# All subtractions of the expert up weights on VectorE instead of one in eight on GpSimd

**Profile.** The page is one execution under the profiler, slowest core; times in us unless marked ns, Lnnn a source line. Parts: engine busy times, 40 slices in busy tenths (PEclk is TensorE's granted clock), DMA queues, the critical chain, the costliest instruction groups (busy, mean ns, idle before and its releaser), DMA issues. The chain is left out here.

```text
span 1026.8 us, 16388 instructions
## 1 busy us (share of the span) xinstructions
PE 974.3 (95%) x5084; PEld 780.2 (76%) x5084; DVE 749.7 (73%) x1320; ACT 579.5 (56%) x896; POOL 422.1 (41%) x375
## 2 busy tenths in 40 slices
PE   8999999999999899998987998899999999999996
PEld 7778877778766676787767888678887777877784
DVE  4677888769854353456685756499898898998888
ACT  4555655445333533243533532488887787887885
POOL 5154453223200000013242321466777667776674
PEclk9999999999999899999998999999999999999998
DMA  9877677766845216326343321988888888888883
GB/s 313 288 251 260 215 259 242 264 217 227 276 134 184 98 61 227 122 95 189 111 135 112 122 85 50 337 336 317 349 318 336 330 312 327 344 315 342 325 331 140
DMA packets 79430, 238.58 MB, mean 232 GB/s; under 512 B 12876, under 2 KB 19077, under 8 KB 66066
## 3 DMA queue, kind: packets, MB, share of 16 engines
q1 hardware_dynamic: 66146, 196.60, 52.7%
q0 software_dynamic: 12656, 40.91, 11.7%
q10 hardware_dynamic: 576, 0.41, 0.1%
HBM read 235.58 MB, written 2.16 MB: 232 GB/s over the span
## 5 line engine op out<-in xcount | busy, mean ns | idle before, releaser
L1913 PE MATMUL bank<-w_hi,a_hi 128*128 128x512 f32 (+2 forms) x512 | 205.3, 401 | 10.1 <-DVE w_lo L1331 4.5
L1913 PE MATMUL bank<-w_hi,a_lo 128*128 128x512 f32 (+2 forms) x512 | 196.5, 384 | 0.0
L1913 PE MATMUL bank<-w_lo,a_hi 128*128 128x512 f32 (+2 forms) x512 | 196.2, 383 | 0.0
L1331 DVE TENSOR_TENSOR w_lo<-ring,w_hi 128x1024 fp32r<-128x1024 f32 (+2 forms) x132 | 152.7, 1182 | 50.0 <-ACT w_hi L1014 45.8
L1014 ACT ACTIVATE w_hi<-ring 128x1024 fp32r<-128x1024 f32 (+2 forms) x140 | 141.0, 1023 | 73.9 <-PE bank L1913 70.1
L1726 DVE TENSOR_TENSOR up_lo<-raw_weights,up_hi 128x1024 fp32r<-128x1024 f32 x120 | 146.3, 1255 | 0.0
L1179 ACT ACTIVATE up_hi<-raw_weights 128x1024 fp32r<-128x1024 f32 x136 | 136.0, 1054 | 0.0
L1913 PEld LDWEIGHTS bank<-w_hi,a_hi 128*128 128x128 f32 x512 | 96.3, 188 | 39.4 <-issue 17.7
L807 POOL TENSOR_SCALAR mean_squares<-mean_squares 128x8 f32<-128x8 f32 (+2 forms) x32 | 10.3, 323 | 281.6 <-ACT logits L967 201.9
L1913 PEld LDWEIGHTS bank<-w_hi,a_lo 128*128 128x128 f32 x512 | 96.2, 188 | 19.8
L1913 PEld LDWEIGHTS bank<-w_lo,a_hi 128*128 128x128 f32 x512 | 96.4, 188 | 18.2 <-issue 1.4
(11 more groups left out here) (284 smaller groups left out, 1926.9 us busy)
## 6 DMA issues: line engine op xcount, KB each, us to landing
raw_weights<-in_w_dram SPq DMA_DIRECT2D x102, 1024.0 KB, 7.0
ring<-in_w_in_dram SPq DMA_DIRECT2D x58, 1024.0 KB, 5.8
merged<-in_w_ada_dram POOLq DMA_DIRECT2D x96, 256.0 KB, 4.3
ring<-in_w_out_dram SPq DMA_DIRECT2D x8, 1024.0 KB, 6.1
ring<-in_w_branch_dram SPq DMA_DIRECT2D x6, 1024.0 KB, 4.9
bias<-rel_rows SPq DMA_DIRECT2D x40, 128.0 KB, 5.1
ring<-in_ws_dram SPq DMA_DIRECT2D x2, 1024.0 KB, 4.8
merged<-in_x_dram SPq DMA_DIRECT2D x2, 512.0 KB, 5.1
```

The lines of the kernel that those rows point to most:

```text
L1331: dve.tensor_tensor(w_parts[1][:, 2 * p:2 * p + 2, 0:w], view(JOB[it[1:3]], kind)[:, 2 * p:2 * p + 2, :], w_parts[0][:, 2 * p:2 * p + 2, 0 ...
L1913: mm = pe.matmul(ps[:, 0:wide], a_parts[za][:, k, t * P:(t + 1) * P], w_parts[zw][:, k, 0:wide], start=start, stop=stop)
```

**Starting point.**

- median of 3 runs: 1029.1 us (1026.54 to 1029.26)
- the profiled execution: 1028.71 us, span 1026.8 us
- PE busy: 974.3 us (95%)
- DVE (VectorE) busy: 749.7 us (73%)
- ACT (ScalarE) busy: 579.5 us (56%)
- POOL (GpSimd) busy: 422.1 us (41%)
- up_lo on DVE, L1726: x120, 146.3 us, mean 1255 ns
- up_lo on POOL, L929: x16, 43.6 us, mean 2723 ns
- window 750 to 800 us, in the expert loop: PE 48.88, DVE 44.25, ACT 38.94, POOL 35.68 us busy of 50; 344 GB/s; PEclk 1.00

**Task.**

```python
def swiglu(x, w1, w3, w2):
    return (jax.nn.silu(x @ w1) * (x @ w3)) @ w2

def moe(h, w_router, router_bias, w1, w3, w2, ws1, ws3, ws2):
    ...
    def expert_block(args):
        e, toks, gs = args
        xb = t[toks]
        return swiglu(xb, w1[e], w3[e], w2[e]) * gs[:, None]
```

**Patch.** The subtraction of piece (0,0) for whole blocks, done by GpSimd during the half block before, is removed there and VectorE does it, ahead of its other three pieces. The semaphore up_lo now counts eight pieces for a pair of blocks instead of seven, pool_lo goes, and the waits of TensorE and of the loads follow.

```diff
@@ sync engine, loads of expert weights @@
-                        sp.wait_ge(S("up_lo"), 14 * m + {0: -3, 1: 1, 2: 4, 3: 8}[r])
+                        sp.wait_ge(S("up_lo"), 16 * m + 4 * r - 4)
                         sp.sem_inc(S("begun"), 1)
-                        if r % 2 == 0:
-                            sp.wait_ge(S("pool_lo"), 2 * m + r // 2 - 1)
-                            sp.sem_inc(S("begun"), 1)
@@ GpSimd @@
-            def rest_of_up_weights(i, r):
-
-                gp.wait_ge(S("up_hi"), 4 * i + 1)
-                gp.sem_inc(S("begun"), 1)
-                gp.tensor_tensor(up_lo[:, r % 2, 0:KT // 2, 0, :], raw_up(raw[:, 1 - r % 2, :], 0, 0),
-                                 up_hi[:, r % 2, 0:KT // 2, 0, :].bitcast(F32), ALU.subtract).then_inc(S("pool_lo"), 1)
-
...
                     with gp.If(n_work > i):
-                        if r % 2:
-                            rest_of_up_weights(i + 1, (r + 1) % BODY)
                         make_pick(i + 3, (r + 3) % BODY, m4 + 1 + (r + 3) // BODY)
@@ VectorE, expert_block, half block @@
                 rest_of_whole_rows(pair(1), 1)
-                for kh, m in PIECES_OF_UP[1:]:
+                for kh, m in PIECES_OF_UP:
                     rest_of_up_weights(i + 1, nxt, kh, m)
                 for hf in range(2):
                     rest_of_y(i, r, hf)
@@ TensorE, expert_block @@
-                        pe.wait_ge(S("up_lo"), 7 * pair(0) + (6 if half else 2) + k // 2)
-                    if k == 0 and not half and not (isinstance(i, int) and i == 0):
-                        pe.wait_ge(S("pool_lo"), pair(0))
+                        pe.wait_ge(S("up_lo"), 8 * pair(0) + (6 if half else 2) + k // 2)
```

More of the change, by code:

```diff
@@ L769, in _ @@
                     else:
-                        sp.wait_ge(S("up_lo"), {2: 4, 3: 8}[r])
+                        sp.wait_ge(S("up_lo"), 4 * r - 4)
                         e = load_up(r, r)
```

**Effect.** Run time went up by 1.2%.

The changed kernel takes 1039.98 us (median, 1039.41 to 1040.66) against 1028.47 us before in the same comparison: 11.5 us more, ratio 1.012 with a 95% interval of 1.0103 to 1.0136. The profiled execution took 1039.81 us with a span of 1037.9 us, 11.1 us more than before. The granted clock is 0.99 in both.

What follows compares the result with a forecast made beforehand. The prediction took TensorE to bound the expert loop; sixteen stalls of 0.7 us, 11 us, less up to 3.9 us of gather waits, gave +7 us, so 1036 us, range 1030.5 to 1041.

Steps and rivals of the forecast that it cites:

- the first stall: At the half block's up product, piece (0,1) comes at 810.29 plus about 0.1 us, needed at 809.70: about 0.7 us.
- TensorE is the limit of the expert loop: In the expert loop TensorE idled only for a gather, 3.9 us in all; every other engine waits for it.
- relief of GpSimd buys nothing: In the expert loop, freeing GpSimd gains nothing by itself; the question is whether VectorE's longer list reaches TensorE.
- The last two pieces: Up weights in the half block: ready by 812.75, needed at the product's fifth step at about 813.1; nothing added.
- The gather waits of 3.9 us: TensorE's waits in the window: gathers land no later while TensorE arrives later, taking back up to 3.9 us.
- The multiply that makes hT: Moves from 816.61 to about 817.8, its transpose from 818.00 to about 818.6; just fits.
- The sum: Over the expert loop: 16 x 0.7 = 11 us, less up to 3.9 us of gather waits, gives +7 us.
- The other way out: Without GpSimd's 2.72 us subtraction, gathers land sooner, taking back 3.9 us, stall hidden: about 1025 us; faster given 0.06.

**Why the prediction was right in its direction and missed a term.**

The measured outcome, 11.5 us slower, has one main cause: in the half block VectorE now makes four pieces where it made three, and the new one stands in front of the one that TensorE waits for next. TensorE, which had waited for hardly anything but a gather, loses 0.88 us in each pair of blocks against an undisturbed pair: 0.54 us where it waits for the low part of the up weights, and 0.39 us around the transposes of hT (the hidden values), less 0.05 us elsewhere. With the same subtraction moved ahead into an idle 1.6 us of VectorE the kernel took 1031.2 us instead of 1040.0; with GpSimd's subtraction kept and the same work merely repeated on VectorE it took 1037.5 us.

The prediction said 1036 us, between 1030.5 and 1041, and the time, 1040.0 us, is inside. The direction, the place and the first stall were foreseen; a second stall was not. Point by point:

- TensorE is the limit of the expert loop, and relief of GpSimd buys nothing. Right. With GpSimd's subtraction left out and nothing put in its place the kernel took 1031.3 us, 2.3 us more than before; it bought nothing and even cost a little, which was not foreseen.
- The second piece, (0,1), would be late by 0.7 us in each of sixteen pairs. Right in place and mechanism, a little too large: the delay is 0.54 us. The first two pieces take 2.35 us together in the changed kernel, not 2.47 us, since the mean of 1.23 us had been read from a row of three whose last piece is the longest; and the product begins 0.06 us behind the piece, where 0.1 us had been put for the signal. The last two pieces were in time, as said: the product's fifth step began at 840.18, 0.5 us behind the last piece. (That step began at 812.58 in the pair read before, so with 0.7 us more it is 813.3 and not 813.1; nothing hangs on it.)
- The gather waits of 3.9 us would be swallowed by the later TensorE. Right: from 690 to 1020 us the changed kernel has none. One of 1.2 us appeared at the start of the loop, which no run isolates.
- The multiply that makes hT would slip by 1.2 us and just fit behind a TensorE that is late as well. Here the prediction failed: it put this hand-over at nothing. It read the slack from one pair, in which hT was finished 0.75 us ahead of the weight loads of its transposes. But in that pair TensorE had just stood 0.81 us at a gather; in pairs without such a wait hT was finished 0.04 to 0.13 us ahead, mostly 0.05 us. (In its own terms, too, the step does not hold: if the gather wait swallows the 0.7 us, TensorE is not late at the transposes of that pair.) In the changed kernel hT is 0.96 us later in the pair and TensorE only 0.46 us, so the weight loads wait 0.5 us, 15 times, 7.9 us in all, of which 0.39 us per pair reaches the pair's length. With one down-weight subtraction taken from in front of hT and put behind it, the kernel took 1035.8 us, 4.2 us less.
- That the number came near is partly luck. The missed term is 16 x 0.39 = 6.2 us; the forecast was only 4.5 us short (7 against 11.5), because the first stall had been put 0.16 us a pair too large, 2.6 us in all.
- The sum. Sixteen times 0.88 us less 3.9 us is 10.2 us; the spans differ by 11.1 us. The rest lies at the beginning and end of the loop and was not isolated.
- The other way out, earlier picks and gathers that land sooner for 1025 us, did not happen. The gathers that TensorE waits for are issued behind the building of put, which waits for the scatter of the block, whenever pick is done: 1.52 us behind the start of a block with GpSimd relieved, 1.50 us before. With GpSimd's subtraction left out and made by nobody the gather waits were 6.0 us in the stretch where they had been 3.9 us; why is open.

A saturated VectorE was not the cause either: with the piece moved into the gap VectorE was busy 94% of a stretch of the loop, against 91% in the changed kernel, and the kernel was 8.8 us faster.

**What to carry to other kernels.**

An operation given to an engine with idle time costs what it delays, and that is read where the engine's next consumer waits: put it into the idle gap of the engine's own timeline (here 1.6 us ahead of hT) and not at the head of a run of results that are wanted at once. When the list of an in-order engine grows by 1.2 us, follow the delay to every later hand-over until an idle gap longer than it takes it up; a first stall of 0.5 us on the consumer covers only 0.5 us at the second. Read the slack of a hand-over from a turn of the loop in which nothing else held the consumer up: here it was 0.05 us, and 0.75 us beside a gather wait. Taking work off an engine that nobody waits for gave nothing here.

**What the runs showed of the hardware.**

A pick of 128 x 128 on GpSimd has no fixed time. Over the same stretch (690 to 1010 us), minimum, median and maximum in ns, first with the piece moved into VectorE's gap, then with it repeated on VectorE and GpSimd's own kept:

```profile
L907 POOL TENSOR_SCALAR pick<-slots,block_cols x60: 593/1136/2764, 693.3 to 1009.4; 128x128 fp32r<-128x128 f32 x60
```

```profile
L910 POOL TENSOR_SCALAR pick<-slots,block_cols x58: 602/614/732, 699.0 to 1008.9; 128x128 fp32r<-128x128 f32 x58
```

The same instruction takes from 0.6 us up to 2.8 us; the arithmetic of a pick is the same in all runs. Thirty of the sixty in the first view take over 0.75 us, and each of these begins within 0.05 us of the start of one of VectorE's weight subtractions; in the second view none is that slow. The Trainium skill (SBUF — State Buffer, "SBUF: two separate sides") says that a VectorE instruction with two SBUF inputs and a GpSimd instruction that reads SBUF exclude each other for a whole instruction. By that rule the spread is the wait for a subtraction; the traces agree in that every slow pick runs beside one, and no run here isolates it. It did not move the time, as nobody waited for a pick in this stretch.

The Trainium skill (GPSIMD Engine Reference, "Performance versus the Vector engine") measures an fp32 addition of two inputs, 2048 elements long, at 1.96 times VectorE's time. The subtraction here, 1024 elements long, took 2.72 us on GpSimd and 1.2 us on VectorE, 2.3 times, so the order agrees and the ratio is larger. But the slower engine was the cheaper place for it, because its result was ready at 806.53 us and first waited for at 809.70 us, 3.2 us later, in the pair of the kernel before that was read.
